# Moving the sums of conditioning sections between TensorE and VectorE in a two-layer diffusion backbone

## What was changed

Sections 2 and 3 are both summed by VectorE among the items of the input projections, section 2 starting right behind the turn of section 0, and both are turned there. TensorE makes two late sections instead of three (4 and 5, in the first two heads), and section 6 takes the place behind attention that section 3 had. The ring has the slots that stood empty (`none`) filled with section 6's rows.

```diff
--- before.py
+++ after.py
@@ -35,9 +35,10 @@
 
 SECTIONS = 12
 EARLY = 4
-LATE = 3
-HOLES = (EARLY + LATE, SECTIONS - 1)
-MIDDLE = (EARLY + LATE + 1, EARLY + LATE + 2, EARLY + LATE + 3)
+LATE = 2
+BEHIND = EARLY + LATE
+HOLES = (BEHIND + 1, SECTIONS - 1)
+MIDDLE = (BEHIND + 2, BEHIND + 3, BEHIND + 4)
 LAT = QL + KVL + ROPE
 MIX_IN = POOL + LAT
 LROW = QL + KVL + 2 * ROPE
@@ -133,16 +134,17 @@
     o += [("cT", (k,), "VS"[k % 2]) for k in range(K8 // 2)]
     o += [("ada", (3,), "S"), ("ada", (1,), "S"), ("sel", (1, 1), "V"), ("sel", (0, 1), "V")]
     o += [("zpool", (3,), "S"), ("zlat", (4,), "V"), ("zpool", (2,), "S"), ("zlat", (5,), "V"), ("params", (), "V"),
-          ("zlat", (0,), "V"), ("latT", (4,), "S"), ("zpool", (1,), "S"), ("latT", (5,), "S"), ("zlat", (1,), "V"),
+          ("zlat", (0,), "V"), ("latT", (4,), "S"), *conditioning(2), ("zpool", (1,), "S"), ("latT", (5,), "S"), ("zlat", (1,), "V"),
           ("latT", (0,), "S"), ("zpool", (0,), "S"), ("zlat", (2,), "V"), ("latT", (1,), "S"), ("zlat", (3,), "V"),
-          ("latT", (2,), "S"), ("poolw", (3,), "S"), ("poolw", (2,), "S"), ("poolw", (1,), "S"), ("sel", (2, 0), "V"),
-          ("sel", (2, 1), "V"), ("poolw", (0,), "S")]
+          ("latT", (2,), "S"), ("poolw", (3,), "S"), ("poolw", (2,), "S"), ("poolw", (1,), "S"), *conditioning(3),
+          ("poolw", (0,), "S")]
     o += [("value", (k,), "VS"[k % 2]) for k in range(KT - 2)]
     o += [("latT", (3,), "S")]
     return o + [("value", (k,), "VS"[k % 2]) for k in range(KT - 2, KT)]
 
 
-SUMMED = {("params", ()): (0, 2), ("zlat", (0,)): (2, 5), ("zlat", (1,)): (5, 8)}
+SUMMED = {("sel", (0, 1)): (2, 0, 6), ("params", ()): (2, 6, 8),
+          ("sel", (2, 1)): (3, 0, 4), ("zlat", (1,)): (3, 4, 7), ("zlat", (2,)): (3, 7, 8)}
 
 
 MID_TERMS = (("pwg", (0,), 0, 1), ("pwa", (0,), 1, 3), ("inv", (-1, 1), 3, 5), ("pwg", (1,), 5, 6), ("pwa", (1,), 6, 8))
@@ -162,7 +164,7 @@
     first = "V" if kind == "pw2" else "S"
     o = [(kind, (0, 0), "V"), (kind, (0, 1), "V")]
     if kind == "mix":
-        o += conditioning(3)
+        o += conditioning(BEHIND)
     for t in range(1, T):
         o += [(kind, (t, 0), "V")]
         if t == 1:
@@ -283,7 +285,7 @@
 
 ORDER = ([("ada", b) for b in range(4)] + [("mixin", 0), ("mixin", 1)]
          + [("ada", b) for b in range(4, 2 * EARLY)] + [("late", 0), ("late", 1), ("mixout", 0), ("mixout", 1)]
-         + [("none", 0), ("none", 1), ("hole", 0), ("hole", 1)]
+         + [("behind", 0), ("behind", 1), ("hole", 0), ("hole", 1)]
          + [("moe0", n) for n in range(12 * PAIRS) if n not in SPARED]
          + [("pw1", q) for q in range(4)] + [("mid", 0), ("mid", 1)] + [("pw2", 0), ("pw2", 1)]
          + [("hole", 2), ("hole", 3)]
@@ -303,7 +305,7 @@
 
 def arrivals(g):
 
-    turns = {"late": LATE, "mid": len(MIDDLE), "pw1": 2, "none": 0}
+    turns = {"late": LATE, "mid": len(MIDDLE), "pw1": 2}
     turns.update({("moe0", SPLIT): 2, ("moe1", SPLIT): 2})
     return 16 * sum(turns.get(ORDER[n], turns.get(ORDER[n][0], 1)) for n in range(g % SLOTS, g + 1, SLOTS))
 
@@ -583,8 +585,6 @@
             def slot_free(g):
 
                 before = g - SLOTS
-                while ORDER[before][0] == "none":
-                    before -= SLOTS
                 if ORDER[before][0] == "moe0":
                     sp.wait_ge(moe_used, ORDER[before][1] + 1)
                 elif ORDER[before][0] == "moe1":
@@ -595,10 +595,10 @@
                     sp.wait_ge(mid_sum, K8 * (len(MIDDLE) - 1) + K8 // 2 * (ORDER[before][1] + 1))
                 elif ORDER[before][0] == "hole":
                     sp.wait_ge(hole_sum, K8 // 2 * (ORDER[before][1] + 1))
-                elif ORDER[before] in (("ada", 4), ("ada", 5)):
+                elif ORDER[before][0] == "ada" and ORDER[before][1] >= 4:
                     sp.wait_ge(early_sum, K8 // 2 * (ORDER[before][1] - 3))
-                elif ORDER[before] in (("ada", 6), ("ada", 7)):
-                    sp.wait_ge(mix_sum, K8 // 2 * (ORDER[before][1] - 5))
+                elif ORDER[before][0] == "behind":
+                    sp.wait_ge(mix_sum, K8 // 2 * (ORDER[before][1] + 1))
                 else:
                     sp.wait_ge(filled, last_use(before) + 1)
 
@@ -751,6 +751,8 @@
                     else:
                         load_slot(l, n)
 
+            for b in range(2):
+                load_rows(GRANULE[("behind", b)], BEHIND, b)
             for i in range(1, LATE):
                 l, at = divmod(EARLY + i, SECTIONS // 2)
                 for b in range(2):
@@ -921,8 +923,11 @@
                     elif s in HOLES:
                         pe.wait_ge(hole_sum, K8 * (HOLES.index(s) + 1))
                         last = ada_turn(bank, half, g2_row[:, :])
+                    elif s == BEHIND:
+                        pe.wait_ge(mix_sum, K8)
+                        last = ada_turn(bank, half, summed_rows)
                     elif s in (2, 3):
-                        pe.wait_ge((early_sum, mix_sum)[s - 2], K8)
+                        pe.wait_ge(early_sum, K8 * (s - 1))
                         last = ada_turn(bank, half, summed_rows)
                     else:
                         drained_through(place(0, "ada", 2 * s + half), "S")
@@ -1744,16 +1749,16 @@
             def hole_terms(l, k0, k1):
                 summed_terms(g2_row[:, :], ("hole", 2 * l), hole_sum, K8 * l, k0, k1)
 
-            def early_terms(k0, k1):
+            def early_terms(s, k0, k1):
                 if k0 == 0:
                     dve.wait_ge(cond_ready, 2)
-                    dve.wait_ge(filled, place(0, "sel", 0, 1) + 1)
-                summed_terms(summed_rows, ("ada", 4), early_sum, 0, k0, k1)
+                    dve.wait_ge(filled, place(0, "sel", 0 if s == 2 else 2, 1) + 1)
+                summed_terms(summed_rows, ("ada", 2 * s), early_sum, K8 * (s - 2), k0, k1)
 
             def mix_terms(k0, k1):
                 if k0 == 0:
                     dve.wait_ge(late_turned, 2 * LATE)
-                summed_terms(summed_rows, ("ada", 6), mix_sum, 0, k0, k1)
+                summed_terms(summed_rows, ("behind", 0), mix_sum, 0, k0, k1)
 
             def middle_terms(i, k0, k1):
 
@@ -1846,7 +1851,7 @@
                     if s == MIDDLE[2]:
                         chain(amplitude(1, 1))
                         fold_router(1)
-                    elif s == 3:
+                    elif s == BEHIND:
                         fold_router(0)
                     return
                 elif kind == "xT":
```

## The computation

```python
m = jax.nn.silu(c) @ ada_w[l] + ada_b[l]
sh1, sc1, g1, sh2, sc2, g2 = [t[:, None, :] for t in jnp.split(m, 6, axis=-1)]
...
h = modulate(rms_norm(x, norm1_g[l]), sh1, sc1)
if even:
    z = h @ mix_w_in[i]
    q = mla_q(z[..., POOL_DIM:KV_OFF], q_norm_g[i], w_uq[i], rope)
    k, v = mla_kv(z[..., KV_OFF:], kv_norm_g[i], w_ukv[i], rope)
    ...
    attn = latent_attention(q, k, v, k_c, v_c)
    pool = multiscale_pool(z[..., :POOL_DIM], pool_w[i], pool_scale[i])
    y = jnp.concatenate([pool, attn], axis=-1) @ mix_w_out[i]
else:
    y = conformer_conv(h, *conv_args)
x = x + g1 * y
h2 = modulate(rms_norm(x, norm2_g[l]), sh2, sc2)
x = x + g2 * expert_choice_moe(h2, router_w[l], exp_wg[l], exp_wu[l], exp_wd[l])
```

## Baseline

| what | before |
|---|---|
| time, median of 3 runs | 1495.52 us (1493.55 to 1497.3) |
| profiled execution, its time | 1491.18 us |
| profiled execution, its span | 1489.4 us |
| TensorE busy | 1379.2 us (93%) |
| VectorE busy | 517.1 us (35%) |
| ScalarE busy | 222.4 us (15%) |
| granted TensorE clock, mean | 0.984 |
| HBM read | 492.99 MB |
| chain that ended last, by engine | TensorE 61%, DMA 30%, VectorE 5% |

### One profiled run, no edit

How to read it: one execution, slowest core, us unless ns; L and a number is a source line. 1 busy time by engine, 2 the same in 40 slices (tenths; PEclk the granted TensorE clock), 3 DMA queues, 4 the chain that set the end, 5 groups by cost and what they waited for, 6 DMA issues and landing times.

```text
span 1489.4 us, 14381 instructions
## 1 busy us (share of the span) xinstructions
PE 1379.2 (93%) x5661; PEld 564.7 (38%) x5661; DVE 517.1 (35%) x953; ACT 222.4 (15%) x461; POOL 77.5 (5%) x155
## 2 busy tenths in 40 slices
PE   6999999979999988889989999997999998898997
PEld 3545555434333323233334444443433332332322
DVE  3446777650122211112134865654121221121113
ACT  3244341111010001000012121310110010000001
POOL 1010000000000000000000300010000000000001
PEclk9999999989999999999999999998999999999999
DMA  9839304679999999999998326667999999999995
GB/s 365 311 135 333 133 1 168 250 290 369 429 428 429 429 428 428 428 427 427 420 402 295 135 80 222 247 258 290 385 426 430 426 428 429 428 428 428 425 422 223
DMA packets 77787, 500.20 MB, mean 336 GB/s; under 512 B 12904, under 2 KB 13695, under 8 KB 47518
## 3 DMA queue, kind: packets, MB, share of 16 engines
q1 hardware_dynamic: 71934, 486.18, 80.2%
q0 software_dynamic: 2304, 8.39, 1.5%
q10 hardware_dynamic: 3488, 4.76, 0.9%
HBM read 492.99 MB, written 6.31 MB: 335 GB/s over the span
## 4 chain that ended last, share of the span: by engine, by line
PE 61%; DMA 30%; DVE 5%; issue 1%; POOL 1%; ACT 1%; SPq 0%; DVEq 0%; POOLq 0%; ACTq 0%
PE PS L1243 27%; DMA ring<-in_exp_wd_dram 6%; PE PS L1035 6%; DMA ring<-in_exp_wu_dram 5%; DMA ring<-in_exp_wg_dram 4%; PE PS L818 4%; DMA hT<-in_exp_wu_dram 4%; PE PS L875 4%; PE PS L863 4%; PE PS L1316 4%; DMA hT<-in_exp_wg_dram 2%; DMA arena<-in_exp_wg_dram 2%; PE PS L1115 2%; DMA arena<-in_exp_wu_dram 2%; PE PS L956 2%; PE PS L1136 1%
## 5 line engine op out<-in xcount | busy, mean ns | idle before, releaser
L1243 PE MATMUL PS<-ring,arena 128*64 128x512 f32 x2112 | 554.3, 600 | 33.6 <-DMA ring<-in_exp_wd_dram 15.1
L1243 PEld LDWEIGHTS PS<-ring,arena 128*64 128x64 f32 x2112 | 176.6, 137 | 347.8 <-issue 331.3
L1243 PE MATMUL PS<-arena 128*64 128x512 f32 x464 | 209.7, 599 | 6.9 <-DMA hT<-in_exp_wg_dram 5.4
L2079 DVE TENSOR_TENSOR x<-x,PS 128x512 f32<-128x512 f32 x124 | 85.1, 687 | 352.2 <-PE PS L1316 352.2
L1316 PE MATMUL PS<-arena 128*128 128x512 f32 x256 | 138.6, 631 | 0.0
L1243 PE MATMUL PS<-hT,arena 128*64 128x512 f32 x288 | 132.1, 609 | 6.8 <-DMA arena<-in_exp_wd_dram 5.9
L1035 PE MATMUL PS<-ring,hT 128*128 128x512 f32 x256 | 112.8, 596 | 2.6 <-DMA ring<-in_conv_w_pw_dram 2.6
L2123 DVE SCALAR_TENSOR_TENSOR arena<-PS,arena,g_row 128x512 f32<-128x512 f32 x32 | 22.7, 747 | 232.3 <-PE PS L1243 199.6
L1243 PEld LDWEIGHTS PS<-arena 128*64 128x64 f32 x464 | 61.5, 138 | 76.0 <-issue 76.0
L1611 ACT ACTIVATE arena<-PS 128x512 f32<-128x512 f32 x32 | 17.4, 594 | 475.8 <-PE PS L1243 475.8
L1243 PE MATMUL PS<-xn,arena 128*64 128x512 f32 x152 | 70.9, 610 | 2.7 <-DVE arena L2109 1.5
(11 more groups left out here) (214 smaller groups left out, 1208.5 us busy)
## 6 DMA issues: line engine op xcount, KB each, us to landing
ring<-in_exp_wg_dram SPq DMA_DIRECT2D x46, 2048.0 KB, 29.8
ring<-in_exp_wd_dram SPq DMA_DIRECT2D x44, 2048.0 KB, 28.2
ring<-in_exp_wu_dram SPq DMA_DIRECT2D x42, 2048.0 KB, 24.7
ring<-in_ada_w_dram SPq DMA_DIRECT2D x24, 2048.0 KB, 10.5
arena<-in_exp_wg_dram SPq DMA_DIRECT2D x10, 2048.0 KB, 20.3
hT<-in_exp_wu_dram SPq DMA_DIRECT2D x10, 2048.0 KB, 28.8
arena<-in_exp_wu_dram SPq DMA_DIRECT2D x6, 2048.0 KB, 30.4
xn<-in_exp_wd_dram SPq DMA_DIRECT2D x10, 1024.0 KB, 27.6
```

The costliest lines, as they stand in the source:

```text
L1243: last = nc.tensor.matmul(PS[64 * e:64 * e + 64, bank + half, :], lhs[:, k, 64 * e:64 * e + 64], w[e][:, half * N:(half + 1) * N], start=k ...
L2079: v.tensor_tensor(part, part, PS[:, 6 + i % 2, :], ALU.add).then_inc(scat_added, 1)
```

## Timing with the edit

Change in run time: +0.4%.

| what | before | after |
|---|---|---|
| time, median of 20 runs | 1492.39 us | 1498.55 us |
| ratio after / before, 95% interval | | 1.004 (1.0031 to 1.0048) |
| profiled execution, its time | 1491.18 us | 1497.75 us |
| profiled execution, its span | 1489.4 us | 1495.9 us |
| granted TensorE clock, mean | 0.984 | 0.979 |

The change makes the kernel slower by 6.2 us (interval 4.6 to 7.2 us, the ratio's times 1492.39). The forecast was no change, 1495.1 us with a range up to 1498.5. It was added to a time before of 1495.52 us, the median of three runs, which lies 3.1 us above the median of 20.

A forecast was written before the change was run, and what follows sets the result against it. TensorE was taken to set the pace between 42 and 260 us. Terms of -3.7 + 1.1 + 1.8 = -0.8 us, with perhaps 0.5 us back, meant no change that matters: 1495.1 us, range 1491.5 to 1498.5.

The forecast's parts named there:

- The gap that the six terms were to fill: Input projections: section 2's first six terms, 7.1 us, fill VectorE's idle 7.5 us before 57.90, if both halves have landed.
- The wait for the last two terms: Input projections: TensorE reaches section 2's turn at 68.05, its last terms end near 69.9, so it stands about 1.8 us.
- The clock: TensorE behind the waits in the input projections: the prediction names no change of speed and gives it no term.
- The second turn in the projections: Input projections: two sections instead of one are turned there, eight more transposes, costing 1.1 us.
- The late section taken out of the third head: Attention, third head: sixteen matmuls and eight transposes fewer on TensorE, a gain of 3.7 us.
- The sum: Whole kernel: -3.7 + 1.1 + 1.8 = -0.8 us, perhaps 0.5 us back from a late second half; no change that matters.
- The slow side: Input projections: second half lands near 60 us, VectorE delays latent drains, TensorE lacks banks; some 5 us, 1500.5 us, chance 0.08.

## Afterwards

### Why the prediction was wrong

The kernel became 6.2 us slower (1492.39 to 1498.55, ratio 1.0031 to 1.0048) where no change was forecast. The main cause is the early turn of section 2 in the input projections. VectorE sums the section, as soon as it has landed, in front of drains that TensorE needs, and the turn comes before the sum is done, so TensorE waits 2.02 us for the copy of some small parameters, which stands behind these drains, and 2.10 us for the last two terms and runs about 1.7 us longer at a lowered clock behind them. Put alone into the kernel before, that early sum and turn cost 5.3 us (1498.07 against 1492.75). With the turn alone moved two items later in the changed kernel the time was 1494.02 us, and with both sections turned late, from two buffers, 1492.47 us.

**The gap that the six terms were to fill.** The forecast put section 2's first six terms, 7.1 us, into VectorE's idle 7.5 us before the first latent drain, on condition that the section had landed, and priced a miss at 0.5 us. This is the step that failed. The condition did not hold: the first term waited 3.55 us for its load, to 53.42, and the fifth, the first of the second half, to 58.62. The drain came at 61.15 instead of 57.90 and the parameters' copy 2.0 us late, and TensorE waited for that copy for 2.02 us. The second half is what decided: two terms from 58.62 on take 2.5 us, so the drain could not come before 61.1, however early the first half. With only the first half's four terms left in this gap, and both sections turned late, the first term waited 3.00 us, to 52.93, and yet the drain came at 58.47 and TensorE did not wait for the copy. In the kernel before no instruction waited for these loads, because their first use came at 67.23; that is no sign of when they landed. The traffic of the kernel before could have told it. Throughput (GB/s) in 40 slices of 1 us, from 40 to 80 us:

```profile
GB/s 445 278 415 399 424 421 424 426 418 418 414 414 401 422 406 388 273 43 19 25 6 1 8 16 41 69 275 385 426 406 414 418 426 426 401 410 172 0 0 0
```

The traffic stays at some 400 GB/s until about 56 us, and section 2 is the last large load issued in it (only 0.25 MB of pooling weights and small tables stand behind it); a half of 2 MB takes some 5 us at 414 GB/s. So the second half could hardly be there before 55 us, nor the first before 50 (estimates from this row), and the gap began at 50. The Trainium skill, "DMA: Bandwidth & Descriptors", section "Two DMAs through the same engine are not ordered", says that within one queue of one DMA engine descriptors start in order, which does not order their writes; here the two halves, issued one behind the other, became usable in that order, at 53.42 and 58.62 us.

**The wait for the last two terms.** TensorE was to stand in front of the turn until VectorE had done the two terms that follow the parameters' copy. Forecast 1.8 us, measured 2.10 us: the mechanism was right, and the size near. But it was thought to be the only wait, and it came on top of the one for the parameters: TensorE's arrival at the turn (69.93 us, 68.05 in the forecast) and the end of the terms (71.87, forecast 69.9) both came about 2 us late.

**The clock.** The forecast held TensorE's speed constant, a term put at nothing. Behind the two waits, with only 0.4 us of transposes between them, the granted clock was 0.54 and 0.61 in the windows from 72 to 76 us. From the turn's start to the end of the pooling projection 6.07 us passed (72.03 to 78.10); in the kernel before, at a clock of 1.00, eight transposes took 0.95 us and the projection 3.44 us from start to next start, 4.4 us together. So the low clock cost 1.7 us here; with the early sum and turn alone in the kernel before it cost 2.8 us (7.2 us for the same, 71.28 to 78.47). With the turn two items later one wait of 1.71 us was left, the clock stayed at 1.00, and 4.2 us of the loss were gone.

**The second turn in the projections.** Forecast 1.1 us for eight more transposes; with both sections turned there and no early turn the first head started 1.6 us later than before. The transposes cost what was forecast; about 0.5 us more is a short wait of TensorE (0.31 us) and its seam, which the forecast left out.

**The late section taken out of the third head.** Forecast 3.7 us, half the difference of two pairs of heads; measured 3.2 us, since that head went from 19.4 to 16.2 us. The mechanism was right, the size a little high: half of a sum over two heads is not the third head's own. The kernel before had a better yardstick in its fifth head, which has the same work as the third but no section, and ran from 172.46 to 188.59 us, 16.1 us.

**The sum.** Forecast -3.7 + 1.1 + 1.8 + 0.5, near nothing. The trace shows -3.2 + 7.1 us in front of the experts: 4.1 us of waits, 1.7 us of clock, about 1 us for the second turn and some 0.3 us at the seams. That is 3.9 us; the profile has the experts' first matmul 3.3 us late, or 3.8 us if one adds the 0.5 us by which that execution had been ahead. That 1498.55 us lies so near the forecast's range (up to 1498.5) is luck: the range was laid around a time before of 1495.52 us, from three runs, and from the median of 20, 1492.39, no change would have been 1492 us.

**The slow side.** The forecast's way to a slower kernel was that the second half lands only near 60 us and holds up VectorE in front of the latent drains, some 5 us in all; to a slower kernel it gave a chance of 0.08. The half did come at 58.6 us and the loss was 6.2 us, so the path was the right one with too small a chance. Two links differ: TensorE did not run out of banks, it waited for the parameters and for the sum, and the low clock was not among the costs.

**What stays open.** 3.9 us in front of the experts do not make 6.2 us (interval 4.6 to 7.2). In the two profiled executions the rest lies in the convolution module, where two stretches of matmuls took 1.7 us longer each at a lower clock (8.80 against 7.11 us, 5.40 against 3.70 us). The other profiled executions do not tie them to the change. The first stretch took 8.80 us with the two buffers, a kernel that as a whole was no slower than before, 8.69 us with the early turn alone and 7.11 us with the turn two items later; the second took 3.70 us in all three. With one profiled execution of each kernel, whether the change makes such stretches more frequent stays open, and so does the cause of what is left of the 6.2 us.

### What to carry to other kernels

Before work is moved into an engine's idle gap, ask when its data can be there: an operand that nothing waits for today may land at any time before its present use, and the DMA throughput around the gap can tell. An engine that works through a fixed list makes everything behind a late operand late, drains of the busiest engine among it, so put the part that may wait behind those drains and the consumer some items later. And price two short waits of TensorE that lie close together with the slower matmuls behind them, not only with their own length.

### What the runs showed of the hardware

In these records TensorE's granted clock is 1.00 or about 0.50 wherever a window lies whole in a fast or a slow stretch (0.50 from 72 to 76 us with the early turn alone, 1.00 from 68 to 72 us with the turn two items later). The Trainium skill, "TensorE: Matmul & The Clock Gate", section "What's actually happening", has the same two, 1.2 and 2.4 GHz, and the windows at 0.50 and 1.00 agree. What was not expected is that the length of a single wait does not tell whether the clock falls. In the input projections a low clock followed waits of 2.02 and 2.10 us close together, and of 1.03 and 2.10 us, but not one of 1.71 us alone. At the start of the convolution module, in front of the same 16 matmuls, waits of 2.59 and 2.06 us left it at full speed (7.11 us), while 2.09, 2.50 and 3.46 us did not (8.80, 8.69 and 8.80 us). And in front of the routing the same wait of 1.22 us was followed by eight matmuls in 5.40 us in the changed kernel and in 3.70 us with the turn two items later:

```profile
784.09 7.11 PE L1040 MATMUL PS<-ring,hT 128*128 128x512 f32 x16 [2.06 <-DMA ring<-in_conv_w_pw_dram]
...
960.88 3.70 PE L877 MATMUL PS<-ring,hT 128*128 128x512 f32 x8 [1.22 <-DVE shift_row L1914]
```
